# Running part of the next tile's mixer inside the MLP down-projection of the current tile

### What does this kernel compute?

```python
def hybrid_layer(x, ...):
    hn = rms_norm(x, norm1_g)
    g_b, g_c, x_a, x_l, g_l = jnp.split(hn @ w_in, [...], axis=-1)      # 1024 -> 2560
    c_a, new_conv_a = causal_depthwise_conv(g_c * x_a, conv_a_buf, conv_a_w)
    out_a = g_b * c_a                                                   # mixer A
    c_l, new_lru_buf = causal_depthwise_conv(x_l, lru_buf, lru_conv_w)
    h_seq, h_last = rg_lru(c_l + lru_conv_b, h0, lru_wa, lru_ba, lru_wx, lru_bx, lru_a_param, reset_first)
    out_b = h_seq * jax.nn.gelu(g_l)                                    # mixer B
    x = x + jnp.concatenate([out_a, out_b], axis=-1) @ w_out            # 1024 -> 1024
    hm = rms_norm(x, norm2_g)
    x = x + jnp.square(jax.nn.relu(hm @ w_up)) @ w_down                 # 1024 -> 4096 -> 1024
    return x, new_conv_a, new_lru_buf, h_last
# then y = rms_norm(x, norm_f_g), for the prompt and for the sample streams
```

### What was edited?

The down-projection of each 512-row tile is split into two passes over the 32 weight chunks: rows 0 to 255 into banks 0 to 3, then rows 256 to 511 into banks 4 to 7. Each pass loads all 32 chunks. During the second pass, the next tile's mixer runs its first four steps, in between the chunks: `p1` of block 0 with the first piece of the epilogue, `p1` of block 1 with the second piece, `p2` of block 0, `p1` of block 2. These steps use banks 0 to 3. The mixer becomes a generator that the next tile finishes. The last tile, of 256 rows, has no split.

```diff
+        allowed = {"banks": list(range(8))}
         def nextbank():
-            b = st["bank"] % 8
+            a_ = allowed["banks"]
+            b = a_[st["bank"] % len(a_)]
...
-        def mixers_b(args, hooks=(), pre=None):
+        def mixers_b_gen(args, hooks=(), pre=None):
...
             ks[0] = mixer_b_p1(0, *args)
             if pre is not None:
                 pre()
+            yield 1
             ks[1] = mixer_b_p1(1, *args)
             hook(0)
+            yield 2
             mixer_b_p2(ks[0])
+            yield 3
             ks[2] = mixer_b_p1(2, *args)
+            yield 4
             hook(1)
             mixer_b_p2(ks[1])
...
+        def main_tile(xs_list, N, Sq, L, ydst, yrow0, pb_t, pb_bufs, xb_t, xb_bufs, h0_t, h0_bufs, fix, so3, so_buf,
+                      mid_hook, start_hook, prev_epi, extra0=None, cur_gen=None, next_factory=None):
+            J = N // 128
+            my_epi = epilogue_parts(xs_list, ydst, yrow0)
+            if cur_gen is None:
+                cur_gen = make_mix_gen(N, Sq, L, pb_t, pb_bufs, xb_t, xb_bufs, h0_t, h0_bufs, fix, so3, so_buf, prev_epi, extra0)
+            for _ in cur_gen:
+                pass
...
-            for kc in range(32):
-                slot, sbuf_ = ring_load(CH_DOWN + kc)
-                fns = []
-                for j in range(J):
...
-                S.group("pe", fns, [sbuf_, uT_b[kc]], [bank_b[i] for i in range(2 * J)])
...
+            def down_pass(js):
+                for kc in range(32):
+                    slot, sbuf_ = ring_load(CH_DOWN + kc)
+                    fns = []
+                    for j in js:
+                        for half in range(2):
+                            fns.append(lambda e, kc=kc, j=j, half=half, slot=slot: e.matmul(
+                                out=bank_ap(2 * j + half), lhsT=uT[:, kc * 512 + j * 128:kc * 512 + (j + 1) * 128],
+                                rhs=slot[:, half * 512:(half + 1) * 512], start=(kc == 0), stop=(kc == 31)))
+                    S.group("pe", fns, [sbuf_, uT_b[kc]], [bank_b[2 * j + h_] for j in js for h_ in range(2)])
+                    yield kc
...
+            if next_factory is not None and J == 4:
+                for _ in down_pass((0, 1)):
+                    pass
+                down_adds((0, 1))
+                next_gen = next_factory(my_epi)
+                allowed["banks"] = [0, 1, 2, 3]
+                st["bank"] = 0
+                nsteps = 0
+                for kc in down_pass((2, 3)):
+                    if kc in (4, 11, 18, 25) and nsteps < 4:
+                        next(next_gen)
+                        nsteps += 1
+                down_adds((2, 3))
+                allowed["banks"] = list(range(8))
```

More of the change, by code:

```diff
@@ L578, in mixers_b @@
             mixer_b_p3(ks[3])
+        def mixers_b(args, hooks=(), pre=None):
+            for _ in mixers_b_gen(args, hooks, pre):
+                pass
         def mixer_a(c, N, Sq, L, pb_t, pb_bufs, so3, so_buf, hi):
@@ L622, in epilogue_parts, with make_mix_gen @@
             return [(lambda i=i: stage(i)) for i in range(5)]
-        def main_tile(xs_list, N, Sq, L, ydst, yrow0, pb_t, pb_bufs, xb_t, xb_bufs, h0_t, h0_bufs, fix, so3, so_buf,
-                      mid_hook, start_hook, prev_epi, extra0=None):
-            J = N // 128
+        def make_mix_gen(N, Sq, L, pb_t, pb_bufs, xb_t, xb_bufs, h0_t, h0_bufs, fix, so3, so_buf, prev_epi, extra0=None):
             pe_ = list(prev_epi) if prev_epi else [None] * 5
@@ L636, in mk @@
                 return f
-            mixers_b((N, Sq, L, xb_t, xb_bufs, h0_t, h0_bufs, False, fix, so3, so_buf, 0),
-                     [mk(1, None), mk(2, None), mk(3, None), mk(4, lambda: mixer_a(0, N, Sq, L, pb_t, pb_bufs, so3, so_buf, 0)),
-                      lambda: mixer_a(1, N, Sq, L, pb_t, pb_bufs, so3, so_buf, 0)], pre=pe_[0])
+            return mixers_b_gen((N, Sq, L, xb_t, xb_bufs, h0_t, h0_bufs, False, fix, so3, so_buf, 0),
+                                [mk(1, None), mk(2, None), mk(3, None),
+                                 mk(4, lambda: mixer_a(0, N, Sq, L, pb_t, pb_bufs, so3, so_buf, 0)),
+                                 lambda: mixer_a(1, N, Sq, L, pb_t, pb_bufs, so3, so_buf, 0)], pre=pe_[0])
+        def main_tile(xs_list, N, Sq, L, ydst, yrow0, pb_t, pb_bufs, xb_t, xb_bufs, h0_t, h0_bufs, fix, so3, so_buf,
[6 more added lines that the diff above has]
+                pass
             if start_hook is not None:
@@ new lines, in down_adds @@
+            def down_adds(js):
+                for j in js:
+                    x_ap, x_buf = xs_list[j]
+                    tt("dve", x_ap, ps[:, 2 * j * 512:(2 * j + 2) * 512], x_ap, ALU.add,
+                       [bank_b[2 * j], bank_b[2 * j + 1], x_buf], [x_buf])
+            next_gen = None
+            if next_factory is not None and J == 4:
+                for _ in down_pass((0, 1)):
+                    pass
+                down_adds((0, 1))
[9 more added lines that the diff above has]
+                allowed["banks"] = list(range(8))
+            else:
+                for _ in down_pass(tuple(range(J))):
+                    pass
+                st["bank"] = 2 * J
+                down_adds(tuple(range(J)))
+                if next_factory is not None:
+                    next_gen = next_factory(my_epi)
@@ L697, in build_program @@
+            return my_epi, next_gen
         tiles = [("L", xl, lt * 512, 4) for lt in range(4)] + [("M", xp, t * 512, 4) for t in range(4)] + [("M", xs, 0, 2)]
@@ L733, in build_program, with tile_args @@
         soT_s3 = soT_s[:].rearrange("p (c r) -> p c r", r=24)
-        epi = None
+        def tile_args(t):
+            if t < 4:
+                return (512, 1, 512, pbuf_p, pb_p_b, xbuf_p, xb_p_b, h0_p, h0_p_b, "flag" if t == 0 else None,
+                        soT_p3 if t == 3 else None, soT_p_b)
+            return (256, 4, 64, pbuf_s, pb_s_b, xbuf_s, xb_s_b, h0_s, h0_s_b, None, soT_s3, soT_s_b)
+        epi, gen = None, None
         for t in range(5):
@@ L739, in build_program, with mid @@
                 kk2 = {}
-                def mid(i, nx=xs_of.get(ti + 1), kk2=kk2, ti=ti):
+                def mid(i, kk2=kk2, ti=ti):
                     nx = xs_of[ti + 1]
@@ L747, in build_program @@
             end = (lambda ti=ti: load_tile(ti + 1)) if 1 <= t < 4 else None
+            N_, Sq_, L_, pbt, pbb_, xbt, xbb_, h0t, h0b, fix_, so3_, sob_ = tile_args(t)
+            nf = None
             if t < 4:
[L749 to L756, removed]
+                a_ = tile_args(t + 1)
+                nf = (lambda epi_, a_=a_: make_mix_gen(a_[0], a_[1], a_[2], a_[3], a_[4], a_[5], a_[6], a_[7], a_[8], a_[9],
+                                                       a_[10], a_[11], epi_))
+            epi, gen = main_tile(xs_of[ti], N_, Sq_, L_, yp if t < 4 else ys, (t * 512) if t < 4 else 0,
+                                 pbt, pbb_, xbt, xbb_, h0t, h0b, fix_, so3_, sob_, mid, end, epi,
+                                 (lambda: convert_some(8)) if t == 0 else None, gen, nf)
+        for f_ in epi:
+            f_()
         for (soT3, sbuf_, so_t, so_buf2, nr, dst) in ((soT_p3, soT_p_b, so_p, so_p_b, 6, stp_d),
```

### What does the profiler show before the change?

How to read it: one execution, slowest core, us unless ns; L and a number is a source line. 1 busy time by engine, 2 the same in 40 slices (tenths; PEclk the granted TensorE clock), 3 DMA queues, 4 the chain that set the end, 5 groups by cost and what they waited for, 6 DMA issues and landing times.

```text
span 1321.6 us, 15412 instructions; the slowest of 8 cores (1299.5 to 1321.6 us)
## 1 busy us (share of the span) xinstructions
PE 894.1 (68%) x4213; PEld 416.8 (32%) x4213; DVE 509.0 (39%) x692; ACT 466.6 (35%) x816; POOL 314.4 (24%) x424
## 2 busy tenths in 40 slices
PE   0233152376169998466999748699976679986596
PEld 0111020222024443122444313244432234444372
DVE  0384583755233005643300663430086331027312
ACT  0373763855014203712420480351066133017130
POOL 5063553344202200410210140021025013004020
PEclk9966565678579999876999978699988779996798
DMA  9997999769934552252555234355516235554393
GB/s 189 155 117 131 151 127 154 171 99 127 133 123 134 146 153 83 100 183 80 144 145 155 76 115 148 106 143 151 151 64 199 72 94 149 149 159 153 112 286 130
DMA packets 134219, 180.20 MB, mean 136 GB/s; under 512 B 64646, under 2 KB 64706, under 8 KB 133496
## 3 DMA queue, kind: packets, MB, share of 16 engines
q1 hardware_dynamic: 74640, 144.80, 36.5%
q0 software_dynamic: 57952, 33.56, 20.7%
q10 hardware_dynamic: 1544, 0.87, 0.3%
HBM read 193.81 MB, written 33.62 MB: 172 GB/s over the span
## 4 chain that ended last, share of the span: by engine, by line
PE 49%; DVE 16%; ACT 12%; DMA 12%; issue 7%; POOL 3%; DVEq 0%; ACTq 0%; SPq 0%; POOLq 0%
PE ps L673 20%; PE ps L686 19%; DMA sb_ring<-wscr 10%; ACT sb_t_rig L269 5%; PE ps L648 5%; PE ps L452 4%; DVE sb_xsl L272 3%; ACT sb_hb L269 3%; DVE sb_t_xc L281 2%; DVE sb_t_xc_c L281 2%; ACT sb_t_om L269 2%; DMA sb_t_rig<-wx 1%; PE ps L436 1%; DVE sb_hb L276 1%; POOL sb_t_gl L272 1%
## 5 line engine op out<-in xcount | busy, mean ns | idle before, releaser
L452 PE MATMUL ps<-sb_hTa,sb_ring 128*128 128x512 bf16 (+1 forms) x864 | 217.2, 418 | 93.8 <-DMA sb_ring<-wscr 51.5
L673 PE MATMUL ps<-sb_hTb,sb_ring 128*128 128x512 bf16 (+1 forms) x1280 | 264.2, 369 | 7.7 <-DVE sb_hTb L272 7.7
L686 PE MATMUL ps<-sb_ring,sb_uT 128*128 128x512 bf16 x1152 | 249.4, 379 | 3.8 <-ACT sb_rl L269 3.8
L272 DVE TENSOR_TENSOR sb_xsl<-ps,sb_xsl 128x1024 f32<-128x1024 f32 x36 | 42.8, 1219 | 335.5 <-PE ps L686 227.5
L673 PEld LDWEIGHTS ps<-sb_hTb,sb_ring 128*128 128x128 bf16 x1280 | 127.8, 101 | 137.0 <-issue 21.9
L272 POOL TENSOR_TENSOR sb_uT<-sb_rl 128x512 bf16<-128x512 bf16 (+1 forms) x80 | 76.3, 953 | 372.2 <-ACT sb_rl L269 367.5
L452 PEld LDWEIGHTS ps<-sb_hTa,sb_ring 128*128 128x128 bf16 x864 | 94.8, 111 | 212.7 <-issue 149.3
L686 PEld LDWEIGHTS ps<-sb_ring,sb_uT 128*128 128x128 bf16 x1152 | 112.4, 98 | 140.4 <-issue 5.7
L269 ACT ACTIVATE sb_rl<-ps 128x512 bf16<-128x512 f32 (+1 forms) x160 | 88.7, 555 | 178.9 <-PE ps L673 178.9
L436 PE MATMUL ps<-sb_identb,sb_hb 128*128 128x128 bf16 x416 | 44.5, 272 | 133.5 <-DVE sb_hb L276 132.9
L269 ACT ACTIVATE sb_hb<-sb_xsl 128x1024 bf16<-128x1024 f32 x70 | 73.3, 1047 | 171.2 <-DVE sb_xsl L272 149.0
(11 more groups left out here) (109 smaller groups left out, 870.3 us busy)
## 6 DMA issues: line engine op xcount, KB each, us to landing
sb_ring<-wscr SPq DMA_DIRECT2D x484, 256.0 KB, 2.7
sb_xsl<-xl SPq DMA_DIRECT2D x16, 512.0 KB, 10.4
sb_xsl<-xp SPq DMA_DIRECT2D x16, 512.0 KB, 5.0
wscr<-w_up POOLq DMA_DIRECT2D x32, 256.0 KB, 25.2
wscr<-w_down POOLq DMA_DIRECT2D x32, 256.0 KB, 27.1
yp<-sb_xsl POOLq DMA_DIRECT2D x16, 512.0 KB, 3.1
wscr<-w_in POOLq DMA_DIRECT2D x20, 256.0 KB, 33.8
wscr<-w_out POOLq DMA_DIRECT2D x8, 256.0 KB, 20.2
```

Source lines behind the costliest of these rows:

```text
L272: S.op(eng, lambda e: e.tensor_tensor(out=out, in0=in0, in1=in1, op=op), reads, writes)
L452: S.group("pe", [lambda e, kc=kc, slot=slot, b=b: e.matmul(out=bank_ap(b, N), lhsT=slot[:, kc * 128:(kc + 1) * 128], rhs=hTs[hi][:, kc * 5 ...
L673: S.group("pe", [lambda e, kc=kc, slot=slot, b=b: e.matmul(out=bank_ap(b, N), lhsT=slot[:, kc * 128:(kc + 1) * 128], rhs=hTs[1][:, kc * 51 ...
L686: fns.append(lambda e, kc=kc, j=j, half=half, slot=slot: e.matmul(out=bank_ap(2 * j + half), lhsT=uT[:, kc * 512 + j * 128:kc * 512 + (j + ...
```

### How long did it take before?

| what | value |
|---|---|
| time, median of 2 runs | 1328.27 us (1320.76 and 1335.79) |
| profiled execution: its time, its span | 1323.36 us, 1321.6 us |
| spans of the eight cores | 1299.5 to 1321.6 us |
| mean granted clock, core 0 | 0.839 |
| PE / DVE / ACT / POOL busy, share of span | 68% / 39% / 35% / 24% |
| weight ring queue (q1) | 144.80 MB, 36.5% of 16 engines |
| HBM read | 193.81 MB |
| chain that ended last | PE 49%, DVE 16%, ACT 12%, DMA 12%, issue 7% |

### What was predicted before the run?

It took TensorE to bound the down-projection and ScalarE's gate chain the mixers. Net 10.7 us at each of three boundaries, 32 us, and about 4 us at the last made 36 us, hence 1,293 us, from 1,272 to 1,318.

### Did it help?

Faster: a run takes 3.4% less time than it did.

The changed kernel takes 1277.03 us (median of 11 runs) against 1327.74 us for the kernel before in the same comparison (10 runs). The ratio is 0.9663, 95% interval 0.9614 to 0.9713: 3.4% faster.

A forecast was written before the change was run, and what follows sets the result against it.

The forecast's parts named there:

- Which engine bounds which stage: TensorE bounds the down-projection (256 matmuls, 55.41 us); ScalarE's chain of gate activations bounds the mixers that follow.
- shift as a whole: Mixers behind the second gates, with result store and input load, should keep their spacing and all move earlier.
- The start of the second gates: Second channel block's gates start 3.5 us after the down-projection, 21.5 us sooner; a residual add and row statistic remain.
- The price of the moved matmuls: 50 matmuls of 0.216 us move into the down-projection, costing 10.8 us at each 512-row boundary.
- No stall from reading the weights twice: Down weights read twice, about 300 GB/s in the first pass, without stall; about 13 us of chunks buffered ahead.
- The feared hold at 148 GB/s: All cores' streaming held to 148 GB/s: 31 us lost per boundary, about 1,400 us; slower by over 2% had 0.07.
- The sum: Net 10.7 us at each of three boundaries, 32 us, plus about 4 us at the last: 36 us.
- The last boundary: Where the 256-row tile follows, about 4 us won, an estimate by half width.
- The 512-row boundaries: At each of three boundaries, 21.5 us sooner gates against 10.8 us of moved matmuls: net 10.7 us.

The follow-up runs named there:

- two-step kernel: The changed kernel with only the first two of four mixer steps inside the second pass, block 0's gates left behind it; ratio 0.9884 to the kernel before.

### Why was the prediction right, and where its sizes were off?

The main cause: behind each down-projection of a 512-row tile, VectorE and ScalarE had a chain of work 25 us long to do, most of it on the next tile's first mixer blocks, before the gates of the second block could start, and TensorE was busy for only 17 of them. The change does most of this work while TensorE runs the second half of the down-projection. Those gates now start 3.17 us after the down-projection's end instead of 25.03 us, for 10.8 us of matmuls that moved into it. The decisive piece is block 0's gates, on ScalarE: the split alone ran at 0.9908 of the time before; with the projections and convolutions of two blocks moved too, the kernel stayed at 0.9884; with block 0's gates as well, which add two small matmuls, it came to 0.9654, and the whole change to 0.9663. In the two-step kernel these gates also waited 1.48 us for a PSUM bank, so of the 7.6 us that moving them won from one down-projection to the next at most that much is not theirs.

- **Which engine bounds which stage: right, with a gap.** The prediction took TensorE as the bound of the down-projection and ScalarE's gate chain as that of the mixers. With the projection matmuls alone moved, and VectorE's convolutions and all gates left behind, the kernel became slower (1.0044, interval 1.0017 to 1.0072): emptying the stage of matmuls brings nothing there. The gate chain is not ScalarE's alone: VectorE was busy for 22.80 of the 25.03 us ahead of the second gates. And it does not bound the mixers to their end: from the last result store on, TensorE waits for weights that queue behind an input load, and this stretch took 27.01 us before and takes 25.79 us now. The prediction let it shift as a whole, and it did. The Trainium skill says in "Perfetto Trace Analysis", section "Optimization Strategy", that where the most-contended engine changes over time, "performance may be improved by interleaving those regimes". The trace agrees: 14.26 us of ScalarE and 15.98 us of VectorE work fit under a pass in which TensorE was never idle.
- **The start of the second gates: right.** It was estimated at 3.5 us after the down-projection, 21.5 us sooner; measured 3.17 us, 21.9 us sooner.
- **The price of the moved matmuls: right.** 10.8 us were expected per 512-row boundary; the down-projection went from 55.41 to 66.20 us, 10.79 us more.
- **No stall from reading the weights twice: right.** The passes read at 287 and 262 GB/s without a wait of TensorE, in 66.2 us on each of the eight cores, and with half of the second pass's loads left out the kernel took 1275.06 us, a ratio of 0.9648 (0.9626 to 0.9669) against 0.9663. The feared hold at 148 GB/s, with a time of 1,400 us, did not come: with the split alone the down-projection ran at 296 GB/s in 55.42 us. The Trainium skill gives about 358 GB/s as the limit of device memory for one core ("DMA: Bandwidth & Descriptors", section "Specifications"). The rates of the passes lie below it. It is no ceiling for a short stretch, though: while the ring refilled behind the mixers, from 749 to 758 us, core 0 moved 384 GB/s.
- **The sum: right in direction, too small.** 36 us were expected on the way from 1328.27 to 1,293 us; the stretches from one down-projection to the next lost 50.2 us together on core 0 and 46.3 to 50.2 us over the eight cores, the median came to 1277.03 us, and the ratio of 0.9663 makes it 44.7 us of 1327.74. Two terms were mis-sized.
  - **The last boundary**, ahead of the 256-row tile, was put at about 4 us by half width and measured 9.6 us (9.4 to 9.8 us over the cores). Before, the second gates of that tile started at 1199.87 us, 18.5 us after the down-projection's end at 1181.40 us, not half of 25. The residual adds, row statistics and result scaling ahead of them belong to the 512-row tile and do not shrink. After the change they start 3.17 us behind it here too, and the moved matmuls cost 5.5 us.
  - **The 512-row boundaries** were put at 10.7 us each and measured 13.3 to 13.8 us on core 0, where the following figures are from; over the cores they were 10.3 to 13.8 us. The mixers shrank by 21.5 to 23.1 us, about 0.9 us more on average than counted; of the 23.1 us at the second boundary 21.9 us are the earlier gates and 1.2 us the stretch behind the last result store. The prediction let everything behind the mixers keep its length, but it lost 1.5 to 2.5 us at each boundary. Of this, 0.95 us is the wait of TensorE for ScalarE ahead of each 512-row down-projection, which is gone in the rows of all kernels with the split down-projection. The first pass writes only banks 0 to 3, and no longer has to wait until ScalarE has emptied all eight; that the free banks are the reason was read from the code and not tried by itself. The remainder was not taken apart.
- **What the prediction did not see:** the fourth step (block 2's projection, 16 matmuls) carries nothing. Without it the second gates start 3.36 us later, and the down-projection is 3.44 us shorter; the four stretches from one down-projection to the next sum to 776.2 us on core 0 with and without it. It won nothing that stands out of the spread of the cores (776.2 to 779.9 us with it, 775.7 to 783.3 us without).

### What carries over to other kernels?

Where two stages have different limits, fill the one with the work that the other waits for, and find that work by following the chain to its first late instruction: here the largest piece was one block's gates on ScalarE, and the moved matmuls were only their price. Ask of each piece what it brings: the projections alone made the kernel 0.4% slower, two small matmuls with the gates behind them brought 2.3%, and the last 16 matmuls brought nothing. Splitting an accumulation into two passes to free half of its banks costs a second read of the weights; here that price was nothing, since the queue ran ahead of TensorE, and a stretch of the old kernel at 240 GB/s had pointed to it. Then look again at what is left: behind the gates it is now a weight load that stands in the queue behind an input load, which itself waits for a result store; whether another order of these loads would win anything was not tried.

Read more than one core: the one shown here was among the best of eight after the change, and the one that gained least from the split alone.

### What did the runs show of the hardware?

With the split alone, core 0 got 296 GB/s over a whole 55.42 us down-projection, at 97% share of its DMA engines, with TensorE never waiting; in the same window of their own time the other seven cores moved 197 to 297 GB/s. So a DMA share near 100% was no sign of a stall. In the other direction, halving the second pass's loads took the share of its last 34.2 us from 80% to 50% and left their length as it was. Nor did the share tell the rate: it was 97% at 296 GB/s, and 104% at 384 GB/s while the ring refilled behind the changed kernel's mixers:

```profile
749.00:758.00 9.00, 9.00 (x33) 3.66 (x34) 5.58 (x8) 0.59 (x1) 1.18 (x4) 0.78 1.04 384
```

In the profiled execution of the changed kernel the granted clock was 1.00 (2.4 GHz) on all eight cores over 648.03 to 714.23 us, the window of core 0's second down-projection, each by its own time; in core 0's mixers behind it the mean was 0.83.
